# Identity matmuls on TensorE ahead of the later norm turns, behind the first attention and ahead of the last down product of the experts

## What was changed

It adds identity matmuls (128x128 by 128x128, no result is read) in three places:

- in `TileNorm.turn`, ahead of every turn but the first of a norm: 22 of them in a norm of two turns, 32 and 10 in a norm of three. They write the first bank of the norm, so the wait for that bank now stands ahead of them, and they stand ahead of the wait for the scaled rows. This acts on the norm of the start (L1194), behind w_out, w_down, ev_w_out_2 and od_w_out_2.
- 25 of them at the end of the attention that loads bias tables, the first one.
- 16 of them ahead of the last down product of the experts, in both layers.

```diff
     def turn(self, pe, p):
         k = self.k
+        if p:
+
+            self.banks.may_fill(pe, 4 * p)
+            keep_awake(pe, k, self.banks.first, 22 if len(self.pairs) == 2 else (32, 10)[p - 1])
         pe.wait_ge(k.norm_rows.sem, self.rows + 2 * p + 2)
         for u in range(4 * p, 4 * p + 4):
             i, t, c = self.units[u]
...
                 last.then_inc(k.out_full.sem, 1)
+        if self.loads:
+            keep_awake(pe, k, 0, 25)
...
                 x_transposes(t + 2)
+        keep_awake(pe, k, 2, 16)
         down(m - 1, before)
```

## The program it belongs to

```python
def first_block(x, ...):
    xn = rms_norm(x, norm1_g)                       # norm of the start
    mix = attentions(xn @ w_in)                     # first attention, with bias tables
    h = x + mix @ w_out
    hn = rms_norm(h, norm2_g)                       # norm behind w_out
    h = h + (silu(hn @ w_gate) * (hn @ w_up)) @ w_down
    return rms_norm(h, norm_f_g)                    # norm behind w_down, and modulate() on it

def second_block(x, ctx, ...):                      # layers i = 0 (even) and 1 (odd)
    for i in range(2):
        h_l, h_c = modulate(x, ...), modulate(ctx, ...)
        x = x + mod_l[2] * mixer(h_l, h_c)          # ev_w_out_2, od_w_out_2
        tok = modulate(x, norm_ffn[i], ...)         # norm behind them
        x = x + mod_l[5] * hier_moe(tok, ...)       # 16 experts, top 2: gate, up, down
    return x
```

## The kernel as it stood

| | us |
|---|---|
| median of 3 runs | 2180.6 (2175.68 to 2183.47) |
| time of the profiled execution | 2180.7 |
| its span | 2178.9 |
| TensorE busy | 2044.8 (94%) |
| VectorE busy | 987.5 (45%) |
| ScalarE busy | 640.1 (29%) |
| TensorE in the chain that ended last | 81% |
| first 64 matmuls of the w_out projection (L312), from 335.03 | 29.23 |
| its next 64 matmuls (L337), of the same size | 27.74 |
| identity matmuls that are there already (L1018) | 362 of them, 47.3 busy |

### One profiled run, no edit

The page is one execution under the profiler, slowest core; times in us unless marked ns, Lnnn a source line. Parts: engine busy times, 40 slices in busy tenths (PEclk is TensorE's granted clock), DMA queues, the critical chain, the costliest instruction groups (busy, mean ns, idle before and its releaser), DMA issues.

```text
span 2178.9 us, 26728 instructions
## 1 busy us (share of the span) xinstructions
PE 2044.8 (94%) x10064; PEld 1096.3 (50%) x10064; DVE 987.5 (45%) x1792; ACT 640.1 (29%) x1344; POOL 188.8 (9%) x222
## 2 busy tenths in 40 slices
PE   7999999999999999898998998999989999989993
PEld 4554674444444444456556744533335688463331
DVE  2002771487777001378736614433217577253223
ACT  2002661100000001422225503343325566134332
POOL 3000110011111000022100000111001000011001
PEclk9999999999999999899999999999989999999997
DMA  9433101576775321211101003688754100067984
GB/s 280 117 78 126 40 11 39 183 243 231 241 245 210 116 68 62 81 39 39 62 17 59 6 15 139 250 304 311 290 188 147 62 18 2 0 254 297 337 331 183
DMA packets 103868, 311.64 MB, mean 143 GB/s; under 512 B 8839, under 2 KB 42791, under 8 KB 85312
## 3 DMA queue, kind: packets, MB, share of 16 engines
q1 hardware_dynamic: 73360, 178.50, 23.5%
q0 software_dynamic: 22576, 103.09, 13.6%
q10 hardware_dynamic: 7808, 28.35, 3.3%
HBM read 280.47 MB, written 34.68 MB: 145 GB/s over the span
## 4 chain that ended last, share of the span: by engine, by line
PE 81%; issue 7%; DVE 4%; PEld 3%; DMA 2%; ACT 2%; PEldq 0%; POOLq 0%; ACTq 0%; POOL 0%; DVEq 0%; SPq 0%
PE ps L2895 14%; PE ps L2341 10%; PE ps L312 8%; PE ps L337 8%; PE ps L1613 6%; PE ps L801 5%; PE ps L2322 5%; PE ps L847 4%; PE ps L822 4%; PE ps L2683 3%; PE ps L1589 2%; PEld ps L1369 2%; PE ps L1018 2%; PE ps L2308 1%; PE ps L1369 1%
## 5 line engine op out<-in xcount | busy, mean ns | idle before, releaser
L2895 PE MATMUL ps<-wide 128*128 128x512 f32 x704 | 306.0, 594 | 2.3 <-issue 1.3
L2341 PE MATMUL ps<-wide,Z 128*64 x576 | 254.9, 595 | 2.1 <-DVE Z L2441 2.1
L2342 PE MATMUL ps<-T,Z 128*64 128x512 f32 x576 | 254.9, 595 | 0.0
L2895 PEld LDWEIGHTS ps<-wide 128*128 128x128 f32 x704 | 132.4, 190 | 171.8 <-issue 170.6
L865 ACT ACTIVATE T<-T,nm 128x128 f32<-128x128 f32 (+5 forms) x208 | 139.8, 673 | 102.3 <-DVE nm L931 102.2
L2341 PEld LDWEIGHTS ps<-wide,Z 128*64 128x64 f32 x576 | 75.9, 137 | 152.1 <-issue 152.1
L1613 PE MATMUL ps<-wide 128*128 128x512 f32 (+1 forms) x384 | 149.7, 547 | 0.5 <-issue 0.5
L2322 PE MATMUL ps<-wide,Z 128*64 x288 | 131.3, 599 | 4.4 <-ACT Z L2400 4.4
L1140 DVE SCALAR_TENSOR_TENSOR Z<-Z,wide 128x2048 f32<-128x2048 f32 x56 | 131.6, 2349 | 2.8
L2323 PE MATMUL ps<-Z 128*64 128x512 f32 x288 | 131.4, 599 | 0.0
L801 PE MATMUL ps<-T 64*128 64x256 f32 (+1 forms) x864 | 113.7, 382 | 11.2 <-DVE nm L931 8.9
(11 more groups left out here) (379 smaller groups left out, 2949.9 us busy)
## 6 DMA issues: line engine op xcount, KB each, us to landing
wide<-in_experts SPq DMA_DIRECT2D x96, 1024.0 KB, 7.7
Z<-in_mod_w POOLq DMA_DIRECT2D x32, 1024.0 KB, 5.3
moe_out<-Z ACTq DMA_DIRECT2D x36, 512.0 KB, 5.6
X<-in_mod_w POOLq DMA_DIRECT2D x16, 1024.0 KB, 5.2
wide<-in_w_gate SPq DMA_DIRECT2D x22, 512.0 KB, 5.4
wide<-in_w_up SPq DMA_DIRECT2D x22, 512.0 KB, 6.6
wide<-in_w_in SPq DMA_DIRECT2D x10, 1024.0 KB, 9.7
wide<-in_w_down SPq DMA_DIRECT2D x10, 1024.0 KB, 5.1
```

The costliest lines, as they stand in the source:

```text
L2341: pe.matmul(ps[low, p, :], mo.xT[:, p, c, low], w.columns(e, j, at), start=(c == 0), stop=(c == DK - 1))
L2342: last = pe.matmul(ps[high, p, :], mo.xT[:, p, c, high], mo.wgu[:, p, j, at:at + 512], start=(c == 0), stop=(c == DK - 1))
L2895: last = pe.matmul(self.gu.bank(u)[:, 0:self.n], w, self.rhs(c), start=(c == 0), stop=(c == DK - 1))
```

## Timing with the edit

Slower: a run takes 0.95% more time than it did.

The kernel became slower: 2207.87 us (2200.11 to 2211.47, four executions) against 2182.03 us of the kernel before, a ratio of 1.0095 with a 95% interval of 1.0071 to 1.0118. The quotient of the two medians, 1.0118, is the upper end of that interval: the loss is 25.8 us by the medians and 20.7 us by the ratio. The profiled execution took 2200.11 us, with a span of 2198.3 us.

A forecast was written before the change was run, and what follows sets the result against it. The prediction took TensorE, last to end almost everywhere, as the bound. Delays of +11.9 us and gains of -5.7 gave net +6.2, rounded to 6: 2186.6 us, range 2178.5 to 2192.5.

The forecast's parts named there:

- That they fill no idle time: Ahead of the later turns: added matmuls wait for the turn's bank, start when the 2.08, 3.60, 2.98 us idle ends.
- The price of one product: Everywhere products were added: one takes about 0.11 us at full clock (60 in 6.96 us), about twice that at half.
- the four delays of the forecast: Turns at the start +2.4 us, behind w_out +2.4, behind ev_w_out_2 +4.4, behind od_w_out_2 +2.7; sum +11.9.
- its gains as they stood: Behind w_down -2.5 us, first 64 matmuls of w_out -1.5, last down product of layer 0 -1.7; sum -5.7.
- The 42 behind ev_w_out_2: Turns behind ev_w_out_2: 32 and 10 matmuls cost about 5 + 1.1 us, 1.7 back from faster turns, +4.4.
- the 22 behind w_out: Turn behind w_out: 22 matmuls at 0.11 us push the turn back, +2.4 us.
- the 22 at the start: Norm of the start: the 16 transposes at 14.37 us are on the chain as well, so +2.4 us.
- the 22 behind od_w_out_2: Turn behind od_w_out_2, at half clock: about 4.2 us of matmuls, 1.5 back from a faster turn, +2.7.
- a gain of 2.5 us: Behind w_down: last turn 1.9 instead of 3.65 us, next stage about 1.8 less, part paid by the delay: -2.5.
- The gains at the other two places: 25 behind first attention end before the stage's meeting, w_out's first 64 matmuls -1.5 us; layer 0's last down product -1.7.
- The 16 ahead of each down product: Ahead of the last down products: they fit its wait; full clock gives -1.7 us in layer 0, nothing in layer 1.
- The way to the other side: Matmuls mostly hide in waits, clock stays up behind the mixers' turns, gains alone remain: 2174 us; chance of faster 0.13.

## Afterwards

### Why the prediction was wrong: each product was taken at half its length

**The main cause.** The forecast was 6 us more; it became 25.8 us by the medians, 20.7 by the ratio of 1.0095. The identity products ahead of the later turns of the norms (a turn is 16 transposes of normalised rows) lengthen the path of TensorE, and each takes twice the time that the forecast gave it, 0.22 instead of 0.11 us at full clock. They wait for a bank of PSUM, the memory that TensorE writes, that VectorE frees only when the turn itself could start, and the transposes of the turn stand behind them. With these products alone the kernel was slower by a ratio of 1.0079 (1.0049 to 1.0109); with those behind the first attention and ahead of the down products alone it was unchanged, 0.9992 (0.9976 to 1.0008). The 42 products behind ev_w_out_2, alone, gave 1.0045 (1.0027 to 1.0062), 9.8 us by the ratio and 9.0 by the medians; the trace of the whole change shows a delay of 10.4 us there.

**That they fill no idle time was predicted, and held.** The prediction read from the releaser, VectorE's take, that the added products could not start earlier than the turn. In the profile after, TensorE idled 2.00, 3.50 and 2.88 us ahead of the products behind w_out, ev_w_out_2 and od_w_out_2, where it had idled 2.08, 3.60 and 2.98 us ahead of the transposes. When the same products wrote a bank that was free, without this wait, the loss shrank from 1.0079 to 1.0012 (0.9995 to 1.0029).

**The price of one product was the step that failed.** The prediction took 0.11 us for one at full clock, from 60 instructions in 6.96 us. But a float32 product of this kind is two instructions. The kernel before shows it: its calls for 36, 30 and 62 products stand in its trace as 72, 60 and 124 instructions. The 60 instructions of the forecast are 30 products. Pieces of its chain:

```profile
1629.90 16.59 PE ps L1018 x124
...
1935.20 9.93 PE ps L1018 x72
```

The profile after has 414 matmuls more for 207 products. So one product costs 0.22 us at full clock and about twice that at half. With each product at twice its length, the four delays of the forecast come to 4.8 us at the start, 4.8 behind w_out, 10.5 behind ev_w_out_2 and 6.9 behind od_w_out_2, an estimate from its own terms; with its gains as they stood, the net is +21.3 instead of +6.2. The 42 behind ev_w_out_2 were put at 4.4 us net and lengthened the stretch by 10.4; the 22 behind w_out at 2.4, measured 6.5; the 22 at the start at 2.4, measured 5.3; the 22 behind od_w_out_2 at 2.7, measured 3.4. The last came near by luck: the forecast had half the length at half clock, and in the profile after the clock stayed at 1.00 there (44 instructions in 5.18 us). With the products ahead of the turns alone it did not, and the same 44 took 6.80 us. Behind w_down a gain of 2.5 us was forecast; the stretch with the turns became 3.9 us longer (11.3 us of products came in, 3.1 us of idle time between the transposes went, and 32 transposes took 3.8 instead of 7.6 us, at full instead of half clock), and the first 32 matmuls of the next stage gave 1.7 back (2.79 instead of 4.46 us). Half as many products gave 1.0024 (1.0008 to 1.0041) instead of 1.0079. The Trainium skill, FP8 and Floating Point Precision, TensorE Precision Notes, says that true FP32 makes four passes through the array; four passes of 128 columns at 2.4 GHz are 0.21 us, an estimate from that page, and the trace agrees with 0.22 for one product. A transpose is one instruction of 0.11 us in the same trace.

**The clock took part of it, and was not in the sum behind w_out.** There the kernel before had full clock in both turns. After, it fell 0.9 us after the products had begun, at about 400.6 us, with TensorE busy since 399.65, and was back at full at about 403.8. Windows of the profile after:

```profile
400.00:401.00 1.00, 1.00 (x10) 1.00 (x9) 0.38 (x1) 0.00 (x0) 0.00 (x0) 0.79 0.24 83
...
402.00:403.00 1.00, 1.00 (x6) 1.00 (x6) 0.00 (x0) 0.00 (x0) 0.00 (x0) 0.50 0.00 0
...
404.00:405.00 1.00, 1.00 (x11) 1.00 (x11) 0.00 (x0) 0.00 (x0) 0.00 (x0) 1.00 0.00 0
```

Ahead of them TensorE had idled for 2.00 us. The 44 instructions took 6.81 us; in the free bank, without idle time ahead, the same 44 took 5.08 us. So 1.7 of the 6.5 us are the clock's and 4.8 the products'. Behind ev_w_out_2, 64 instructions took 10.07 us behind the wait and 7.41 without it: there the clock fell in the idle time, and products that start when it is over are themselves slow. This does not come every time, as the 22 behind od_w_out_2 show.

**The gains at the other two places came, and were paid for there.** The first 64 matmuls of w_out ran in 27.70 us instead of 29.23, and the last down product of layer 0 (the last product of its experts) at full clock, both as forecast. But the 25 products behind the attention, 50 instructions of 5.85 us, did not end ahead of the meeting as forecast: from the start of the last matmuls of the attention to the first of w_out it took 7.11 us instead of 5.02. The 16 ahead of each down product, put at nothing, outlasted the wait by 1.3 us (3.94 instead of 2.62 us from the last transposes to the product), in both layers. The sum, 2.1 - 1.5 + 1.3 - 1.7 + 1.3 = +1.5 us, is within the interval of the kernel that had only these (0.9976 to 1.0008 is -5 to +2 us).

**The way to the other side did not come in this kernel, but exists.** The prediction named the gains alone, with the products hidden in waits and the clock up behind the turns, as the case for a faster kernel. With half as many products ahead of the turns alone, in a free bank, TensorE had no idle time left ahead of the last turn behind w_out and behind ev_w_out_2, and the kernel was faster than the one before, 0.9963 (0.9946 to 0.9979). The clock went with it: its 12 executions had a mean granted clock of 0.979 to 0.984, 19 of the kernel before, measured beside them, 0.969 to 0.976. The turns' own stretches account for little of this gain, as the next part says.

**What stays open.** The lengthened stretches add up to more than the time shows. In the whole change the turns' five stretches are 29.5 us longer, 29.3 with all that is named above, while the profiled spans differ by 19.4 us. With half as many, with the 1.7 us behind w_down counted, it is 15 us against 5 by the ratio and 7 by the medians, with half as many in the free bank -1 against -8. The delay at the start was mostly carried on: the first matmul of the next stage starts 5.3 us later than before, and the first of w_out still 5.0 us later; with the products ahead of the turns alone it is 5.5 and 5.5 us, with half as many 2.7 and 1.0. The starts of the stages in the two profiles show where the time came back. The first attention took 2.4 us less than the 25 products at its end explain; its granted clock was 1.00 (204 to 340 us) and 0.97 before (199 to 335 us). The projection ev_w_out_2 gave 2.9 us: at its start the clock was low in the kernel before and high after, behind the same idle time of 1.14 us:

```profile
1250.00:1254.00 4.00, 3.66 (x5) 1.60 (x6) 0.15 (x1) 0.00 (x0) 1.07 (x2) 0.50 0.54 177
```

```profile
1262.00:1266.00 4.00, 3.60 (x9) 1.69 (x10) 0.21 (x1) 0.00 (x0) 1.07 (x2) 1.00 0.48 181
```

The first is the kernel before, the second the one after; the first 96 matmuls there took 44.39 and 41.47 us. About 4.8 us more came back behind the turns of od_w_out_2, to the end of the kernel, and were not traced to a cause. Part of this can be chance: over 26 executions of the kernel before, the mean granted clock ran from 0.968 to 0.977 and the time from 2179.85 to 2194.75 us, the longest at the lowest clock. That agrees with the Trainium skill, TensorE: Matmul & The Clock Gate, Part 1, which says that the same kernel shows another number of slow matmuls from run to run. How much of what came back is chance and how much the change brought was not separated, as one execution of each kernel was profiled.

### What to carry to other kernels

Before work is put into an idle stretch, look at which semaphore ends it: if the filler waits for the same one, it fills nothing and stands ahead of what mattered. Here the same 64 instructions began behind the 3.5 us of idle time in one kernel and in place of it in the other, only because they wrote another bank and so did not wait. And take the price of a filler from its calls in the program set beside their instructions in the trace; a float32 product was two instructions, a transpose of the same shape one.

### What the runs showed of the hardware that was not expected

- A float32 product of 128x128 by 128x128 is two matmul instructions of 0.11 us at full clock, 207 products are 414 instructions; a transpose of a 128x128 tile is one of 0.11 us (16 in 1.91 us with the tail of the last).
- The granted clock fell to 0.50 when TensorE had been at work without a gap for 0.9 us (from 399.65 to about 400.6 us), behind an idle time of 2.00 us. Behind an idle time of 2.88 us, ahead of the 44 instructions behind od_w_out_2, it stayed at 1.00 in the same execution.
- Half the clock cost less in the products of ev_w_out_2 than their number: 64 instructions took 7.41 us at full clock, and 2.66 us more (10.07) with the clock low in the first part.
